# A hybrid decoder layer: the load of x split into own and back columns, and two query tiles projected ahead of keys and values

**Trace summary.** How to read it: one execution, slowest core, us unless ns; L and a number is a source line. 1 busy time by engine, 2 the same in 40 slices (tenths; PEclk the granted TensorE clock), 3 DMA queues, 4 the chain that set the end, 5 groups by cost and what they waited for, 6 DMA issues and landing times.

```text
span 186.5 us, 3521 instructions; the slowest of 8 cores (184.5 to 186.5 us)
## 1 busy us (share of the span) xinstructions
PE 177.9 (95%) x1363; PEld 167.1 (90%) x1363; DVE 121.8 (65%) x358; ACT 61.3 (33%) x140; POOL 9.0 (5%) x28
## 2 busy tenths in 40 slices
PE   7099999999999999999999999999999999999993
PEld 7088999799889999999999999999999999999981
DVE  0271111899415331599999999888888888888853
ACT  2221215085340142833333344222333333233130
POOL 1000000000020085000000000000000000000000
PEclk9958999999999999999999999999999999999999
DMA  3999999999997459999999999999999989300003
GB/s 90 217 413 324 336 343 339 341 337 336 346 288 246 185 190 295 311 322 339 353 341 350 329 341 344 336 332 325 320 341 292 348 274 341 128 0 0 4 0 112
DMA packets 8223, 50.38 MB, mean 270 GB/s; under 512 B 912, under 2 KB 1296, under 8 KB 2448
## 3 DMA queue, kind: packets, MB, share of 16 engines
q1 hardware_dynamic: 7920, 49.82, 79.9%
q10 hardware_dynamic: 288, 0.35, 0.8%
HBM read 49.64 MB, written 0.52 MB: 269 GB/s over the span
## 4 chain that ended last, share of the span: by engine, by line
PE 93%; DMA 4%; SPq 0%; DVE 0%; DVEq 0%; issue 0%
PE bank L487 71%; PE bank L665 16%; DMA ring<-weights 4%; PE bank L523 1%; PE bank L569 1%; PE bank L512 1%; PE bank L558 0%; PE bank L678 0%; SPq L285 0%; PE bank L576 0%; PE bank L614 0%; PE bank L536 0%; PE bank L553 0%; DVE prob L889 0%; PE bank L606 0%; PE bank L598 0%
## 5 line engine op out<-in xcount | busy, mean ns | idle before, releaser
L487 PEld LDWEIGHTS bank<-x1g,ring 128*128 128x128 f32 x704 | 81.9, 190 | 1.6
L487 PE MATMUL bank<-x1g,ring 128*128 128x130 f32 x704 | 82.2, 274 | 0.0
L487 PE MATMUL bank<-xg,ring 128*128 128x132 f32 (+2 forms) x288 | 40.8, 301 | 4.4 <-DMA ring<-weights 4.4
L487 PEld LDWEIGHTS bank<-xg,ring 128*128 128x128 f32 x288 | 37.6, 197 | 7.3 <-DMA ring<-weights 4.7
L870 DVE TENSOR_TENSOR wd_lo<-ring,wd_hi 128x1024 fp32r<-128x1024 f32 x22 | 26.8, 1219 | 3.5 <-ACT wd_hi L453 3.5
L453 ACT ACTIVATE wd_hi<-ring 128x1024 fp32r<-128x1024 f32 x22 | 22.8, 1042 | 0.0
L665 PE MATMUL bank<-wd_hi,act_hi 128*128 128x512 f32 x44 | 19.1, 433 | 0.0
L466 ACT ACTIVATE act_hi<-gated 128x128 fp32r<-128x128 f32 x22 | 6.8, 311 | 36.9 <-DVE gated L879 36.9
L665 PE MATMUL bank<-wd_hi,act_lo 128*128 128x512 f32 x44 | 17.4, 395 | 0.0
L464 ACT ACTIVATE silu_g<-acc_g 128x128 f32<-128x128 f32 x22 | 6.8, 310 | 32.1 <-DVE acc_g L863 32.1
L665 PE MATMUL bank<-wd_lo,act_hi 128*128 128x512 f32 x44 | 17.2, 390 | 0.0
(11 more groups left out here) (116 smaller groups left out, 116.0 us busy)
## 6 DMA issues: line engine op xcount, KB each, us to landing
ring<-weights SPq DMA_DIRECT2D x45, 1024.0 KB, 9.8
xT<-x_cols SPq DMA_DIRECT2D x4, 257.0 KB, 7.2
ring<-weights SPq DMA_DIRECT2D x2, 256.0 KB, 7.8
ring<-weights SPq DMA_DIRECT2D x1, 512.0 KB, 8.3
const_sb<-const SPq DMA_DIRECT2D x1, 256.5 KB, 10.3
out_rows<-prob ACTq DMA_DIRECT2D x1, 256.0 KB, 2.1
out_rows<-prob SPq DMA_DIRECT2D x2, 128.0 KB, 1.9
coef_sb<-coef ACTq DMA_DIRECT2D x1, 90.0 KB, 6.4
```

The lines of the kernel that those rows point to most:

```text
L487: mm = pe.matmul(out, w[:, (t * KT + k) * P:(t * KT + k + 1) * P], rhs(k), start=k == 0, stop=k == KT - 1)
```

**Starting point.**

| | before |
|---|---|
| time, median of 3 runs | 190.3 us (188.43 to 190.82) |
| time of the profiled execution | 188.28 us |
| its span, slowest core | 186.5 us (other cores from 184.5) |
| TensorE matmul (PE) busy | 177.9 us, 95% |
| TensorE weight load (PEld) busy | 167.1 us, 90% |
| VectorE (DVE), ScalarE (ACT) busy | 121.8 us (65%), 61.3 us (33%) |
| bytes moved | 50.38 MB, mean 270 GB/s |

**Computes.**

```python
def reference(x, ...):                       # x (1, 1024, 1024) f32
    h = rms_norm(x, attn_norm_w)             # over the 1024 features
    q, k, v, bg, cg, u = split(h @ w_in)     # 512 | 128 | 128 | 512 | 512 | 512 columns
    q, k = rms_norm(q, q_norm_w), rms_norm(k, k_norm_w)        # per head of 64
    attn = sliding_window_attention(q, k, v, sinks)            # window 128, 8 query and 2 key heads
    conv = bg * causal_dwconv3(cg * u, conv_mix_w)
    mix = concat(rms_norm(attn, attn_out_norm_w), rms_norm(conv, conv_out_norm_w))
    x = x + mix @ w_out
    up = causal_dwconv3(rms_norm(x, ffn_norm_w) @ w_up, ffn_conv_w)
    g, uu = split(up)                        # 2816 | 2816
    return x + (silu(g) * uu) @ w_down
```

**Modification.** x comes in two arrays. The own columns (132, with four before them that the convolutions need) come in two halves by features, the first with the norm's weights in front; the back columns (125) come as one transfer behind the first chunk of weights. The first chunk now holds the tiles Q0 and Q1, the second K and V, the third Q2 and Q3, and the products are in that order, with a fourth PSUM bank for V. The gains and squares of x are made first for the own columns and then for the back columns, and their sums are made in three additions each. The matmul that sums the squares moves from the second product to the third (K). The norm's weights leave the table of coefficients. There are 14 warming matmuls, where there were 8. The order in which heads and weights are laid out on the host follows.

```diff
--- before.py
+++ after.py
@@ -36,8 +36,7 @@
 C0 = KW - CW
 
 
-G_X = 0
-G_F = G_X + KT
+G_F = 0
 G_Q = G_F + KT
 G_K = G_Q + 1
 G_A = G_K + 1
@@ -54,7 +53,8 @@
 MASK_H = MASK + 2 * P
 NCONST = MASK_H + BACK
 
-TILE_K, TILE_V, TILE_Q, TILE_C = 0, 1, 2, 2 + GROUP
+TILE_Q = [0, 1, 4, 5]
+TILE_K, TILE_V, TILE_C = 2, 3, 2 + GROUP
 N_IN = TILE_C + 3 * NC
 N_OUT = KT
 TILE_OUT = N_IN
@@ -63,6 +63,13 @@
 
 SLOTS = 8
 
+XB = KW - CW
+X_HALF = KT // 2 * CW
+X_ROW = 576
+X_ADDS = 6
+WARM = 14
+
+
 OUT_PARTS = [slice(0, 512), slice(512, 768), slice(768, D)]
 LAG = 2
 RING = LAG + 2
...
@@ -173,15 +182,23 @@
         wd_hi = sbuf("wd_hi", [P, RING, D], F32R)
         wd_lo = sbuf("wd_lo", [P, RING, D], F32R)
 
+        x_gain = xo[:, 0:KT]
+        x_own = xo[:, KT:KT + KT * CW].rearrange("p (k t) -> p k t", t=CW)
+        x_gain_first = xo[:, 0:KT + X_HALF]
+        x_second = xo[:, KT + X_HALF:KT + 2 * X_HALF]
+        x_back = xb[:, :].rearrange("p (k t) -> p k t", t=XB)
         out_sb = prob[:, :, :].rearrange("p h s -> p (h s)")[:, 0:D]
 
         ident = const[:, IDENT:IDENT + P]
 
 
         bank = [ctx.enter_context(nc.psum_tensor(f"bank{i}", [P, 512], F32)) for i in range(8)]
-        PROJ = bank[0:3]
         SC = bank[3:7]
         MISC = bank[7]
+
+        def proj_bank(n):
+
+            return SC[3] if n == 3 else bank[n if n < 3 else (n - 1) % 3]
         PV = [SC[0], SC[2]]
         OUT_BANK = [3, 4, 7, 0, 1, 2, 3, 4]
         UP = bank[0:5]
...
@@ -280,12 +298,14 @@
 
             quarter = CHUNK // 4
             for i in range(2):
-                for j in range(2):
-                    k = 4 * i + 2 * j
-                    sp.dma_start(xT[:, k:k + 2, :], x_in_d[:, k:k + 2, :]).then_inc(x_in[2 * i + j], 16)
+                if i == 0:
+                    sp.dma_start(x_gain_first, xo_d[0, :, 0:KT + X_HALF]).then_inc(x_own_in[0], 16)
+                else:
+                    sp.dma_start(x_second, xo_d[1, :, 0:X_HALF]).then_inc(x_own_in[1], 16)
                 part = slice(i * quarter, (i + 1) * quarter)
-                sp.dma_start(ring[0][:, part], w_d[0][:, part]).then_inc(k_tile_in[i], 16)
+                sp.dma_start(ring[0][:, part], w_d[0][:, part]).then_inc(q_tile_in[i], 16)
             sp.dma_start(ring[0][:, 2 * quarter:CHUNK], w_d[0][:, 2 * quarter:CHUNK]).then_inc(slot_in[0], 16)
+            sp.dma_start(xb[:, :], xb_d).then_inc(x_back_in, 16)
             for n in range(1, len(ORDER)):
                 if n == 2:
                     sp.dma_start(const[:, :], const_d).then_inc(const_in, 16)
@@ -351,9 +371,12 @@
                 act.activation(dst, ln, ACT.Exp, scale=-0.5).then_inc(done, 1)
 
 
-            for i in range(KT // 2):
-                act.wait_ge(x_in[i], 16)
-                act.activation(xsq[:, 2 * i:2 * i + 2, :], xT[:, 2 * i:2 * i + 2, :], ACT.Square).then_inc(x_squared, 1)
+            for i in range(2):
+                act.wait_ge(x_own_in[i], 16)
+                act.activation(xsq[:, 4 * i:4 * i + 4, XB:KW], x_own[:, 4 * i:4 * i + 4, :], ACT.Square).then_inc(x_squared, 1)
+            act.wait_ge(x_back_in, 16)
+            for i in range(2):
+                act.activation(xsq[:, 4 * i:4 * i + 4, 0:XB], x_back[:, 4 * i:4 * i + 4, :], ACT.Square).then_inc(x_squared, 1)
             act.wait_ge(set_up, 3)
             act.wait_ge(x_summed, 1)
             rsqrt_ln(ln_x[:, :], MISC[:, 0:KW], D, x_ln)
@@ -361,13 +384,15 @@
             rsqrt_exp(r_x[:, :], ln_x[:, :], x_rms)
 
 
-            act.wait_ge(proj_read, TILE_K + 1)
-            act.activation(k_sq[:, :], k_raw[:, :], ACT.Square).then_inc(k_squared, 1)
-            act.wait_ge(v_turned, 1)
-            act.activation(v_tok[:, :, :], MISC[:, 0:3 * P].rearrange("p (s e) -> p s e", e=P),
-                           ACT.Copy).then_inc(v_out, 1)
             for j in range(GROUP):
-                act.wait_ge(proj_read, TILE_Q + j + 1)
+                if j == 2:
+                    act.wait_ge(proj_read, TILE_K + 1)
+                    act.activation(k_sq[:, :], k_raw[:, :], ACT.Square).then_inc(k_squared, 1)
+                if j == 3:
+                    act.wait_ge(v_turned, 1)
+                    act.activation(v_tok[:, :, :], MISC[:, 0:3 * P].rearrange("p (s e) -> p s e", e=P),
+                                   ACT.Copy).then_inc(v_out, 1)
+                act.wait_ge(proj_read, TILE_Q[j] + 1)
                 act.activation(q_sq[:, j, :], q_raw[:, j, :], ACT.Square).then_inc(q_squared, 1)
             act.wait_ge(qk_summed, 1)
             rsqrt_ln(ln_k[:, :], SC[0][:, 0:KW], HD, qk_ln)
...
@@ -490,18 +515,20 @@
 
             def project(n, between=None):
 
-                start = F0 if TILE_Q <= n < TILE_C or (n >= TILE_C and (n - TILE_C) % 3 == 2) else \
+                start = F0 if n in TILE_Q or (n >= TILE_C and (n - TILE_C) % 3 == 2) else \
                     C0 if n >= TILE_C else 0
-                if n >= 3:
-                    pe.wait_ge(proj_read, n - 2)
+                if n >= 4:
+                    pe.wait_ge(proj_read, n - 2 if n >= 7 else n - 3)
 
                 def before(k):
                     if n == 0:
                         pe.wait_ge(x_gained, k + 1)
+                    if n == TILE_K:
+                        pe.wait_ge(x_gained, KT + k + 1)
                     if between:
                         between(k)
 
-                product(PROJ[n % 3][:, 0:KW - start], ("tiles", n - n % 2), n % 2,
+                product(proj_bank(n)[:, 0:KW - start], ("tiles", n - n % 2), n % 2,
                         lambda k: xg[:, k, start:KW], before=before).then_inc(tile_done, 1)
 
             def turn(g):
@@ -526,17 +553,19 @@
 
 
             pe.wait_ge(ones_set, 1)
-            for _ in range(8):
-                pe.matmul(PROJ[2][:, 0:P], ones[:, :], ones[:, :], start=True, stop=True)
-            project(TILE_K)
+            for _ in range(WARM):
+                pe.matmul(MISC[:, 0:P], ones[:, :], ones[:, :], start=True, stop=True)
+            for j in range(2):
+                project(TILE_Q[j])
 
             def sum_squares(k):
-                if k == 1:
-                    pe.wait_ge(x_added, KT // 2)
+                if k == 5:
+                    pe.wait_ge(x_added, X_ADDS)
                     pe.matmul(MISC[:, 0:KW], ones[:, :], x_sum[:, :], start=True, stop=True).then_inc(x_summed, 1)
 
-            project(TILE_V, sum_squares)
-            project(TILE_Q)
+            project(TILE_K, sum_squares)
+            project(TILE_V)
+            project(TILE_Q[2])
 
 
             pe.wait_ge(const_in, 16)
@@ -544,8 +573,7 @@
             for s, first in enumerate((0, 1, 1 + P)):
                 mm = pe.transpose(MISC[:, s * P:(s + 1) * P], vT[:, first:first + P], ident)
             mm.then_inc(v_turned, 1)
-            for j in range(1, GROUP):
-                project(TILE_Q + j)
+            project(TILE_Q[3])
             project(conv_tile(0, 0))
 
             pe.wait_ge(set_up, 3)
@@ -695,23 +723,34 @@
         @block.vector
         def _(dve):
             dve.memset(ones[:, :], 1.0).then_inc(ones_set, 1)
+
+            def gain_x(k, columns, x):
+                dve.tensor_scalar(xg[:, k, columns], x[:, k, :], x_gain[:, k:k + 1], None, ALU.mult).then_inc(x_gained, 1)
+
+            def add_x_squares(part, columns):
+
+                dve.wait_ge(x_squared, 2 * part + 2)
+                dve.tensor_tensor(xsq[:, 0:4, columns], xsq[:, 0:4, columns], xsq[:, 4:8, columns],
+                                  ALU.add).then_inc(x_added, 1)
+                dve.wait_ge(x_added, 3 * part + 1)
+                dve.tensor_tensor(xsq[:, 0:2, columns], xsq[:, 0:2, columns], xsq[:, 2:4, columns],
+                                  ALU.add).then_inc(x_added, 1)
+                dve.wait_ge(x_added, 3 * part + 2)
+                dve.tensor_tensor(x_sum[:, columns], xsq[:, 0, columns], xsq[:, 1, columns], ALU.add).then_inc(x_added, 1)
+
+            own, back = slice(XB, KW), slice(0, XB)
+            for i in range(2):
+                dve.wait_ge(x_own_in[i], 16)
+                for k in range(4 * i, 4 * i + 4):
+                    gain_x(k, own, x_own)
+            add_x_squares(0, own)
+            dve.wait_ge(x_back_in, 16)
+            for k in range(KT // 2):
+                gain_x(k, back, x_back)
+            add_x_squares(1, back)
+            for k in range(KT // 2, KT):
+                gain_x(k, back, x_back)
             dve.wait_ge(coef_in, 16)
-            def add_x_squares(i):
-
-                dve.wait_ge(x_squared, i + 1)
-                if i >= 2:
-                    dve.wait_ge(x_added, i - 1)
-                dve.tensor_tensor(xsq[:, 0:2, :], xsq[:, 0:2, :], xsq[:, 2 * i:2 * i + 2, :], ALU.add).then_inc(x_added, 1)
-
-            for i in range(KT // 2):
-                dve.wait_ge(x_in[i], 16)
-                for k in (2 * i, 2 * i + 1):
```

(51 more changed lines are left out.)

**Predicted.** TensorE was taken to bound the kernel; 1.9 us from the four tiles ending earlier and 0.5 us from earlier issue were its gains. It forecast 187.9 us, range 185.8 to 190.0, without showing the sum to that time.

**Effect.** New time over old: 1.0125, so slower.

The kernel after takes 191.2 us (median of 16 runs, 190.03 to 191.96) against 188.65 us for the kernel before in the same comparison: ratio 1.0125, 95% interval 1.0097 to 1.0153. It is slower by 1.25%, 2.4 us, where a gain was forecast. Ratios here are taken from executions in the faster of two states alone, so that they can differ a little from the ratio of the medians shown. Its profiled execution took 191.51 us, the slowest core's span was 189.7 us (186.0 to 189.7 by core).

What follows compares the result with a forecast made beforehand.

Steps and rivals of the forecast that it cites:

- the head sets the end: Whole kernel: TensorE bounds it, so the end moves by what the head of the run gains, if weights arrive in time.
- an early start at the full clock: Head: first product at 7.8 us instead of 9.21; 14 warming matmuls reach 7.7 us, mostly removing gap and slow clock.
- when K can start: Head, K: needs x, coefficients and two chunks, 3.24 MB; at 393 GB/s after 10 us, not before about 13.9 us.
- earlier issue of the second chunk: Head, loads: some earlier issue of the second chunk adds 0.5 us of gain.
- the clock in K: Head: K, the sum and V run at the full clock, taking 3.5 + 0.4 + 3.5 us.
- a gain of 1.9 us: Head: the four tiles end at 21.3 us, where the same work ended at 23.2 us before.
- strongest way to the other side: Before K: short gap restores half clock, K and V's beginning lose 3.5 us, back columns late: 191.5 us; slower given 0.05.
- a new wait of 2 us: Head, ahead of K: TensorE waits about 2 us anew, for the second chunk and the back columns.
- the gain on the slowest core: Head: first product moves from 9.21 us to an estimated 7.8 us; the four tiles end 1.9 us earlier.

**Why the prediction was wrong.**

**The main cause.** The new order puts the products with the least work for each loaded byte first, while loading is the limit: a Q tile gives 130 columns for its weights, K and V 257. With the order alone changed, the kernel before became 2.0% slower (191.22 us; interval 1.2 to 2.9%), at least as much as with the whole change (1.25%); there TensorE waited inside the first chunk, with the half clock up to 18 us on the slowest core. That work for each loaded byte is the common reason is argued; the waits and the clock are measured. The second chunk lands when it did: at 14.7 to 16.7 us by core before the change, at 15.2 to 16.7 us after it, 15.8 us in the mean both times. Before, K and V kept TensorE at work until 17.8 to 19.7 us, and it never waited for that chunk. In the changed kernel it is through Q0 and Q1 at 12.3 to 15.0 us and then waits for the second chunk, which now holds K and V, until 15.2 to 16.8 us; on five of eight cores K then runs at the half clock. With K and V freed from the second chunk the changed kernel took 187.23 us: 2.2% or 4.2 us less, by the ratios to the kernel before. That wait, with the clock that it costs, is more than the 2.4 us by which the kernel became slower.

**Right: the head sets the end.** The forecast took it that only the start of the run matters. From one fixed matmul of the head (the sum of the squares of k) on the slowest core to the end, seven kernels, the two of the change and five variants, took 159.3 to 159.4 us.

**Right, but worth nothing: an early start at the full clock.** The forecast put the first product at 7.8 us; it came at 6.2 to 7.4 us, and the warming raised the clock: on most cores Q0 and Q1 ran at 0.13 to 0.15 us a record. All of this was won ahead of a wait whose end it could not move. The longer warming alone, on the kernel before, made no measurable difference (ratio 0.9981).

**The step that failed first: when K can start.** The forecast read K's start, 13.9 us, from the bytes: x, coefficients and two chunks are 3.24 MB. The bytes did come at that rate: on the slowest core 235 GB/s over 14 us are 3.29 MB. But on that core the chunk had landed only at 16.0 us, when 242 GB/s over 16 us, 3.87 MB, had moved: 0.6 MB of what was issued behind it was in as well. A count of bytes gives the earliest time at which a transfer can be complete, not the time at which it is. With the later loads held back until the chunk had landed, K still started at 15.15 us in the mean, 0.66 us earlier, so the sharing explains about a third of the two microseconds. The rest lies in the end of the transfer itself: in that run, on core 0, the busy share of the DMA engines fell to 0.66 from 13 to 14 us, to 0.24 in the next half microsecond and to 0.04 in the one after it, and the chunk landed at 15.4 us. Most engines had nothing left to move there, while the load was not yet in. The Trainium skill, page "DMA: Bandwidth & Descriptors", section "Queues, rings and completion order", says that a copy is split over up to 16 engines and that completion is not first in, first out; the trace agrees as far as 0.6 MB of later loads was in before the chunk counted as landed. Why some engines finish so much later is not shown.

The trace of the kernel before had the landing time. On core 0, the one from which the forecast took its rates, the second chunk was issued at 4.8 us and landed 10.4 us later, at 15.2 us:

```profile
L300 SPq DMA_DIRECT2D ring<-weights x1: 738/738/738, 4.8 to 4.8; - x1
DMA to landing us min/median/max: 10.4/10.4/10.4
```

The 0.5 us that the forecast added for an earlier issue of the second chunk came to nothing as well: the chunk was issued at 3.5 to 3.7 us, where it had been 4.7 to 5.6 us, and its landing stayed at 15.8 us in the mean.

**The step that failed next: the clock in K.** The forecast priced K, the sum and V at the full clock, 7.4 us. On a core that kept its clock that was right: 9.28 us from K's start to the transposes of V, less 1.9 us for the Q tile in between. On the slowest core it was 2.9 us more. Together the two terms, 2.1 us of later start and 2.9 us of clock, put the four tiles 5.0 us behind the forecast; a gain of 1.9 us becomes a loss of 3.1 us, and the two profiled executions differ by 3.2 us (191.51 less 188.28). The forecast named just this as its strongest way to the other side, with 191.5 us, and held it unlikely, though its own sum had a new wait of 2 us in it and the trace before showed a clock of 0.50 after an idle stretch. That the two figures are so close is luck: besides the half clock, the rival had late back columns, which landed at 12.3 to 12.9 us, ahead of the chunk, and it left out the later start of K. The proof that the idle time did it: with 12 matmuls of ones in the gap, K on that core started as late, its first ten records took 2.44 us instead of 4.65, and the kernel took 0.4% more than the kernel before instead of 1.25%. The Trainium skill, page "TensorE: Matmul & The Clock Gate", section "Part 1: The HAM clock gate", puts it that "the default state is throttled, and activity releases the throttle"; the trace agrees: a granted clock shown as 1.00 up to 14 us, a mean of 0.76 over two idle microseconds, then 0.50.

**A term that was too large: the gain on the slowest core.** The old start of 9.21 us is that of the slowest core; the eight cores started at 7.3 to 9.2 us, 8.3 us in the mean. Half of them had less to gain than the sum allowed, while any core that loses its clock in K becomes the slowest one.

**What a repair of the order alone would not do.** With K and V put first again but x still split, the kernel took 191.14 us: K then waited for the back columns until 10.2 to 12.6 us and lost the clock there. The split of x suits Q first, and Q first does not suit the loads; as built here, each without the other and both together lost.

**What to carry to other kernels.**

While loads are the limit, put first the products with the most work for each loaded byte, and compare the work that stands ahead of every transfer with the time at which that transfer lands, not only ahead of the first. An earlier start is worth nothing if the next load ends the wait; price a new gap on TensorE with the half clock behind it, and by the core that fares worst. Take landing times from the issues in the trace, since bytes over bandwidth put this one 2 us too early.

**What the runs showed of the hardware that was not expected.**

The granted clock in the rows can miss the half clock at the start of a run. Core 1 of the kernel before shows 1.00 from 10 to 14 us while K runs:

```profile
10.00:14.00 4.00, 4.00 (x12) 2.84 (x11) 2.40 (x6) 0.63 (x1) 0.00 (x0) 1.00 1.00 306
```

But its 18 records from 7.30 us on take 6.99 us up to the sum of squares, 0.39 us each, which is the pace of core 0 in the same execution at a shown clock of 0.50. In both, records start 0.43 us apart at first and 0.22 us apart at the end, on core 1 from about 13 us on. The pace of records of one shape tells the level where the clock's row does not.
